# A hybrid encoder layer on one core: 64 of 512 prompt tokens leave the dense U products for gathered rows, and the top-k arithmetic is rewritten

## Chip, cores and metric

The kernel runs on one NeuronCore of a Trainium2 chip. The metric is the device time of one execution in microseconds. The engines are TensorE (PE, with its weight loads as PEld), VectorE (DVE), ScalarE (ACT), GpSimd (POOL) and SyncE (SP, which here only issues transfers); 16 DMA engines move the data.

## The reference, cut to what matters

One layer over 512 prompt tokens and 128 sample tokens: a mixer (attention and a state-space scan, not touched here) and then a feed-forward of 16384 one-neuron experts, picked per token by product keys:

```python
qh = (xb @ w_pq).reshape(PEER_BLOCK, PEER_HEADS, 2, PEER_HALF)
s = jnp.einsum('thcd,ckd->thck', qh, sub_keys).astype(jnp.float32)
s_top, i_top = lax.top_k(s, PEER_TOPK)                     # 16 of 128 keys, for 8 heads and 2 halves
cand = (s_top[:, :, 0, :, None] + s_top[:, :, 1, None, :]).reshape(PEER_BLOCK, PEER_HEADS, PEER_TOPK * PEER_TOPK)
best, ci = lax.top_k(cand, PEER_TOPK)
e = (jnp.take_along_axis(i_top[:, :, 0], ci // PEER_TOPK, axis=-1) * N_KEYS
     + jnp.take_along_axis(i_top[:, :, 1], ci % PEER_TOPK, axis=-1))
gw = jax.nn.softmax(best, axis=-1).reshape(PEER_BLOCK, PEER_HEADS * PEER_TOPK)
e = e.reshape(PEER_BLOCK, PEER_HEADS * PEER_TOPK)
act = jax.nn.gelu(jnp.einsum('tkd,td->tk', u_tab[e], xb).astype(jnp.float32)) * gw
return jnp.einsum('tk,tkd->td', act.astype(xb.dtype), v_tab[e])
```

A token uses 8 x 16 = 128 of the experts. All arrays are float32, 1024 wide.

## The kernel before

The mixer takes the first part of the span and the last stage of it, `mix`, writes the normed tokens h2 as a high and a low float32r part (`h2h`, `h2l`), keeps the 128 sample tokens also as rows, and makes the queries. Everything else is the function `experts`.

**U products.** For the 512 prompt tokens all 16384 experts are computed. A *block* is 128 experts: SP loads 512 KB of U (`u_raw`, a ring of two), ACT casts the high part (L1863), POOL subtracts it for the low part (L183, `split_low`), and PE runs 24 products of 128 columns of weights against 512 tokens (`hidden`, L1780: eight slices of 1024, times high-high, high-low, low-high). ACT applies gelu (L1869), and SP stores the 256 KB result to a scratch tensor HG. There are 128 blocks. The ring is short: block n's cast and subtraction wait until PE has done block n-2.

**Routing.** While the blocks run, five tiles of 128 tokens go through the top-k: round 0 is the sample tile, rounds 1 to 4 the prompt. PE makes the scores (L1768), ACT copies them, and DVE runs `top_k(r)`: searches over 128 scores (L1962 to L1974), 256 sums of pairs and searches over those (L1978 to L1995), then the key numbers of the 16 winners, which it finds by comparing with 0 to 15, multiplying by the key number and adding up (L2011, L2014, L2017: three passes of 2048 elements, twice). ACT's `weigh` does the exponential at a fixed place in its row of blocks. PE turns the picks by transposition (L1835) ahead of a round's last top block, ACT copies them (L1910), and DVE's `one_hots` makes from them, in 16 *steps* of 8 tokens, one-hot matrices (L2050, L2054). In each step PE runs one block and 8 tokens' products of one-hots (`token_step`, L1791), which give a token's weights as a 128 x 128 map, and ACT copies these out (L1924); each four steps it stores 2 MB of them to a scratch tensor G. The blocks are laid out by hand: 8 at the start, then for each round its top blocks (14, 12, 12, 12) and 16 steps, and 6 at the end.

**Sample tokens.** Their 128 x 128 experts are fetched as rows instead: POOL issues one indirect transfer of 128 rows (512 KB) per slot (L1665, `fetch`), two in each step, into a ring of four, and DVE multiplies and adds each with the token's own row (L2030). A fetch waits until the row that lay in its place has been used; everything behind it on POOL waits too.

**V products.** When all blocks are done, `weigh_values` multiplies HG by G, splits it and V, and PE runs 24 products of 512 columns per block again (L1799), 128 blocks, while POOL fetches the sample tokens' 128 V rows and DVE adds them.

## Time and profile before

| what | value |
|---|---|
| median of 3 runs | 2062.49 us (2058.31 to 2064.45) |
| the profiled execution | 2061.88 us, span 2059.9 us, mean granted clock 0.975 |
| PE / PEld busy | 1936.7 us (94%) / 1596.4 us (78%) |
| DVE / ACT / POOL busy | 1356.7 (66%) / 725.0 (35%) / 662.2 us (32%) |
| transfers | 488.20 MB, mean 237 GB/s |

The shares are means over the whole span; the U blocks run from 556 to 1349 us and the V blocks from there to about 2050 us. Matmuls are pipelined, so the mean time of one (about 390 ns for 512 columns) is longer than the distance from one to the next. A row of the timeline gives the start, the length, engine, line, operation and tile; what stands in brackets is idle time before it and what ended it.

### The profile page before, as it was taken

How to read it: one execution, taken by the hardware profiler on the slowest of the kernel's cores; microseconds unless marked ns; L12 is line 12 of the kernel's file. 1: busy time of each engine (PE TensorE's matmuls, PEld its weight loads, DVE VectorE, ACT ScalarE, POOL GpSimd, SP SyncE). 2: the span in 40 equal slices, each digit the busy share in tenths (PEclk: the TensorE clock that was granted, in tenths of full speed). 3: DMA queues.
4: the chain of work that ended last, by engine and by line, in shares of the span. 5: the costliest groups of instructions: out<-in, count | busy, mean ns of one | idle time of the engine just before them, and what ended most of it. 6: DMA issues, size and time to landing. Idle time of an engine off the chain costs nothing.

```text
span 2059.9 us, 28284 instructions
## 1 busy us (share of the span) xinstructions
PE 1936.7 (94%) x10429; PEld 1596.4 (78%) x10429; DVE 1356.7 (66%) x2426; ACT 725.0 (35%) x959; POOL 662.2 (32%) x471
## 2 busy tenths in 40 slices
PE   6999876596999999999999999999999999999998
PEld 4999444386888788888888878787888888888886
DVE  4243659464389779678777967247666666666666
ACT  3113117531233453455355345423223232323232
POOL 2001200010145665566466456333121222212121
PEclk9999989798999999999999999999999999999999
DMA  8336833621245797598489569889888888888882
GB/s 319 92 98 35 301 124 139 222 99 62 67 138 168 255 363 261 179 355 331 148 306 359 198 213 366 319 307 377 285 299 287 285 298 278 294 290 286 294 291 96
DMA packets 215791, 488.20 MB, mean 237 GB/s; under 512 B 31304, under 2 KB 99400, under 8 KB 210448
## 3 DMA queue, kind: packets, MB, share of 16 engines
q1 hardware_dynamic: 176096, 319.13, 47.7%
q0 software_dynamic: 36864, 134.23, 18.0%
q10 hardware_dynamic: 2736, 33.60, 4.0%
q8 instruction: 55, 0.90, 0.2%
q14 instruction: 40, 0.33, 0.0%
HBM read 410.07 MB, written 76.57 MB: 236 GB/s over the span
## 4 chain that ended last, share of the span: by engine, by line
PE 64%; DVE 4%; DMA 2%; SPq 1%; ACT 1%; POOL 1%; issue 0%; ACTq 0%; POOLq 0%; DVEq 0%
PE experts_ps L1799 32%; PE experts_ps L1780 29%; PE experts_ps L1791 3%; DMA u_raw<-in_uT 1%; SPq L1716 1%; PE experts_ps L1768 1%; POOL u_low L183 1%; ACT u_high L1863 0%; DVE oN L2014 0%; DMA s_vr<-in_v_tab 0%; DVE oN L2011 0%; DMA scratch_HG<-s_ar 0%; DVE picks L2017 0%; SPq L1713 0%; DVE itop L1965 0%
## 5 line engine op out<-in xcount | busy, mean ns | idle before, releaser
L1780 PE MATMUL experts_ps<-h2h,u_high 128*128 128x512 f32 x1024 | 409.3, 400 | 7.3 <-POOL u_low L183 7.3
L183 POOL TENSOR_TENSOR u_low<-u_raw,u_high 128x1024 fp32r<-128x1024 f32 x128 | 321.5, 2512 | 294.1 <-ACT u_high L1863 210.5
L1799 PE MATMUL experts_ps<-s_vh,s_ah 128*128 128x512 f32 x1024 | 399.1, 390 | 4.1 <-DVE s_al L2070 4.1
L1780 PE MATMUL experts_ps<-h2h,u_low 128*128 128x512 f32 x1024 | 400.6, 391 | 0.0
L1780 PE MATMUL experts_ps<-h2l,u_high 128*128 128x512 f32 x1024 | 399.6, 390 | 0.0
L1799 PE MATMUL experts_ps<-s_vl,s_ah 128*128 128x512 f32 x1024 | 398.8, 389 | 0.0
L1799 PE MATMUL experts_ps<-s_vh,s_al 128*128 128x512 f32 x1024 | 398.8, 389 | 0.0
L1665 POOL DMA_INDIRECT gather_rows<-in_v_tab,expert_index x128 | 158.7, 1240 | 516.7 <-DVE u_raw L2079 500.7
L1887 ACT CAST s_vh<-s_vr 128x1024 fp32r<-128x1024 f32 x128 | 134.8, 1053 | 460.1 <-PE experts_ps L1799 438.0
L2068 DVE TENSOR_TENSOR s_vl<-s_vr,s_vh 128x1024 fp32r<-128x1024 f32 x128 | 156.7, 1224 | 211.3 <-ACT s_vh L1887 211.3
L1780 PEld LDWEIGHTS experts_ps<-h2h,u_high 128*128 128x128 f32 x1024 | 192.9, 188 | 48.5 <-POOL u_low L183 10.9
L1799 PEld LDWEIGHTS experts_ps<-s_vh,s_ah 128*128 128x128 f32 x1024 | 192.6, 188 | 44.5 <-DVE s_al L2070 4.5
L1780 PEld LDWEIGHTS experts_ps<-h2h,u_low 128*128 128x128 f32 x1024 | 193.0, 188 | 41.9
L1799 PEld LDWEIGHTS experts_ps<-s_vh,s_al 128*128 128x128 f32 x1024 | 192.6, 188 | 40.0
L1799 PEld LDWEIGHTS experts_ps<-s_vl,s_ah 128*128 128x128 f32 x1024 | 192.5, 188 | 40.1
L1780 PEld LDWEIGHTS experts_ps<-h2l,u_high 128*128 128x128 f32 x1024 | 193.3, 189 | 38.4
L1869 ACT ACTIVATE s_ar<-experts_ps 128x512 f32<-128x512 f32 x128 | 76.5, 598 | 401.4 <-PE experts_ps L1780 401.3
L2079 DVE SCALAR_TENSOR_TENSOR u_raw<-gather_rows,slot_act,u_raw 128x1024 f32<-128x1024 f32 x126 | 160.9, 1278 | 0.0
L2030 DVE CUSTOM_DVE_ANT_0 gather_rows<-gather_rows,experts_ps 128x1024 f32<-128x1024 f32 x128 | 151.5, 1214 | 5.2 <-DMA gather_rows<-in_u_rows,expert_index 4.9
L1863 ACT CAST u_high<-u_raw 128x1024 fp32r<-128x1024 f32 x128 | 133.3, 1042 | 32.5 <-DMA u_raw<-in_uT 32.4
L1665 POOL DMA_INDIRECT gather_rows<-in_u_rows,expert_index x128 | 128.9, 1007 | 46.4 <-issue 21.1
L2050 DVE TENSOR_TENSOR s_vr<-iota,keyb 128x1024 f16<-128x1024 f16 x128 | 83.2, 691 | 91.8 <-PE experts_ps L1791 91.6
(367 smaller groups left out, 2618.0 us busy)
## 6 DMA issues: line engine op xcount, KB each, us to landing
u_raw<-in_uT SPq DMA_DIRECT2D x128, 512.0 KB, 4.2
s_vr<-in_v_tab SPq DMA_DIRECT2D x128, 512.0 KB, 4.5
scratch_HG<-s_ar SPq DMA_DIRECT2D x128, 256.0 KB, 4.7
scratch_G<-token_gates ACTq DMA_DIRECT2D x16, 2048.0 KB, 10.3
s_ar<-scratch_HG SPq DMA_DIRECT2D x128, 256.0 KB, 3.6
token_gates<-scratch_G SPq DMA_DIRECT2D x32, 1024.0 KB, 9.8
mod_first<-in_w_ada SPq DMA_DIRECT2D x4, 2048.0 KB, 9.8
wa_second<-in_w_ada SPq DMA_DIRECT2D x4, 2048.0 KB, 8.7
```

The costliest lines, as they stand in the source:

```text
L183: eng.tensor_tensor(self.low[:, s, :, :], self.raw[:, s, :, :], self.high[:, s, :, :].bitcast(F32), ALU.subtract).then_inc(self.low_done, 1)
L1665: pool.indirect_dma_start(rows[:, k % NGAT, :], None, T[table].rearrange("n p d -> (n p) d"), bass.IndirectOffsetOnAxis(index[:, k:k + 1], ...
L1780: mm = pe.matmul(hP[:, slot, :], w[:, slot, k, :], x[:, k, 0:SEQ], start=(k == 0 and w is u.high and x is m.h2h), stop=(k == KD - 1 and w ...
L1791: mm = pe.matmul(gP[:, v // 4, v % 4, :], hot[:, b, 0, v // 2, :, v % 2], whot[:, b, k, v // 2, :, v % 2], start=(k == 0), stop=(k == NW - 1))
L1799: mm = pe.matmul(yP[:, y, :], a[:, s, t * P:(t + 1) * P], v[:, s, d], start=(start and a is ah and v is vh), stop=(stop and v is vl))
L1863: act.copy(u.high[:, n % 2, :, :], u.raw[:, n % 2, :, :]).then_inc(u.high_done, 1)
L1869: act.activation(ga[:, n % 2, :], hP[:, n % 2, :], ACT.Gelu_apprx_tanh).then_inc(gelu_done, 1)
L1887: act.copy(vh[:, s, :], vr[:, s, :]).then_inc(vh_done, 1)
L2030: dve.tensor_tensor_reduce(row, row, h2S, 1.0, 0.0, ALU.mult, ALU.add, slot_h[:, k:k + 1]).then_inc(dot_done, 1)
L2050: dve.tensor_tensor(hot[:, b, c, :, :, :], spread(iota[:, :, :], 1, UN // 2), pairs(keyb[:, c, :], q), ALU.is_equal).then_inc(hot_done, 1)
L2068: dve.tensor_tensor(vl[:, s, :], vr[:, s, :], vh[:, s, :].bitcast(F32), ALU.subtract).then_inc(vl_done, 1)
L2079: dve.scalar_tensor_tensor(own[:, c, :], row, slot_a[:, k:k + 1], own[:, c, :], ALU.mult, ALU.add).then_inc(row_used, 1)
```

## The change

The last 64 prompt tokens take no part in the dense U products any more. `hidden` and its gelu run over 448 columns; the 64 columns of HG that are left are filled with ones once.

For these 64 tokens the experts' rows are gathered, two slots to a transfer (64 tokens x 2 = 128 rows), 64 transfers of 512 KB in all. Their tokens' rows of h2 are made in `mix` by 16 more transpositions and one more copy. DVE's products with them (`x_dots`) stand in six places of each of the rounds 2 to 4 (21, 21 and 22 of them), and POOL's fetches for them after fixed top blocks (`X_FETCH`: after block 5 two, 6 one, 8 two, 9 two, 11 two, 12 two, 13 three), seven of them being issued in the steps ahead. The ring of gathered rows has seven places instead of four, and up to four fetches stand in a step where two stood. The gelu, times the weight, of each of the 128 slots then goes into the token's weights, in three bfloat16 parts (three products per token instead of two), in eight steps at the very end.

Round 1 is now the last prompt tile, of which only its first 64 tokens have steps (8) of their own; round 4 ends with the 8 steps of the separate tokens (24). The top blocks are 11, 14, 14, 14, and 3 blocks stand at the end.

In `top_k`, only 80 sums of pairs that can hold a winner are searched instead of 256, the winners' places are worked out by eleven small operations on 128 elements, and the comparing and multiplying (L2168, L2173) run on float16 in pairs. ACT instead of DVE makes the float16 keys and the first part of the weights out of PSUM. The 15 parts of G that are stored first are loaded one step before the last one, and the sixteenth is copied inside SBUF; the split gated values lie in the U ring's memory.

```diff
+            pe.wait_ge(h_done, NT - 1)
+            pe.wait_ge(taken, NT)
+            for k in range(KD):
+                for q in range(XQ):
+                    mm = pe.matmul(tP[q * NX:(q + 1) * NX, k, :], h2[:, (NT - 2) % 2, k, P - NX:P], m.ident[:, :],
+                                   start=True, stop=True)
+            mm.then_inc(x_rows_made, 1)
+            pe.wait_ge(x_rows_taken, 1)
...
-NS_BLOCKS, TOPB, STEPB = 8, (0, 14, 12, 12, 12), 16
-END = NKEY - NS_BLOCKS - sum(TOPB) - ND * STEPB
+NX = 64
+NDENSE = SEQ - NX
+XQ = P // NX
+XSLOTS = H * TOPK // XQ
+NS_BLOCKS, TOPB = 8, (0, 11, 14, 14, 14)
 SLOTS = H * TOPK
 NGAT = 4
 UN = 8
 NW = 2
+STAIRS = ((0, 2, 16), (2, 2, 8), (4, 4, 4), (8, 8, 2))
+NCAND = sum(n * w for _, n, w in STAIRS)
+SNAP = 1.5 * 2.0 ** 23
 WEIGHT_UP = 2.0 ** 15
 EV = UN // 4
 STEPS = P // UN
 HS = HT // UN
 PER_STEP = SLOTS // (ND * STEPS)
+XS = NX // UN
+STEPB = (0, STEPS - XS, STEPS, STEPS, STEPS + XS)
+END = NKEY - NS_BLOCKS - sum(TOPB) - sum(STEPB)
+X_TURN = 9
+X_DOTS = {2: (3, 4, 4, 3, 3, 4), 3: (3, 4, 4, 3, 3, 4), 4: (3, 4, 4, 3, 4, 4)}
+X_FETCH = (5, 5, 6, 8, 8, 9, 9, 11, 11, 12, 12, 13, 13, 13)
+X_LATE = 4
+NGU = 7
+TILE = (NT - 1, ND - 1) + tuple(range(ND - 1))
...
+    u_ring = [rows[:, n, :] for n in range(NGAT)] + [vr[:, 2, :], vr[:, 3, :], ar[:, 0:2, :].rearrange("p a n -> p (a n)")]
...
+                def fetch_u(i):
+                    if i >= len(gathers):
+                        return
+                    kind, k = gathers[i]
+                    if i >= NGU:
+                        pool.wait_ge(dot_done, i - NGU + 1)
+                    if (kind, k) == ("x", 0):
+                        pool.wait_ge(x_moved, 16 * XQ)
+                    at = index[:, k:k + 1] if kind == "u" else x_index[:, k:k + 1]
+                    pool.indirect_dma_start(u_at(i), None, T["u_rows"].rearrange("n p d -> (n p) d"),
+                                            bass.IndirectOffsetOnAxis(at, 0)).then_inc(u_row[i % NGU], 16)
+
...
+                        for at in range(TOPB[r]):
+                            low(top_block(r) + at)
+                            for _ in range(X_FETCH.count(at)):
+                                fetch_u(asked)
+                                asked += 1
...
+                        for _ in range(min(X_LATE, done + (q + 1) * PER_STEP + NGU - asked)):
+                            fetch_u(asked)
+                            asked += 1
...
+                    if n - 1 == last_step - 1:
+                        sp.wait_ge(g_out[0], 8 * NHT)
+                        sp.wait_ge(g_out[1], 8 * NHT - 16)
+                        for g in range(2):
+                            load_g(g, g, NHT - 1)
...
-                            mm = pe.matmul(hP[:, slot, :], w[:, slot, k, :], x[:, k, 0:SEQ],
+                            mm = pe.matmul(hP[:, slot, 0:NDENSE], w[:, slot, k, :], x[:, k, 0:NDENSE],
...
+                        for k in range(3 if separate(n) else NW):
+                            one, weighted_one = (x_hot, x_whot(b, k)) if separate(n) else (hot, whot[:, b, k])
+                            mm = pe.matmul(gP[:, v // 4, v % 4, :], one[:, b, 0, v // 2, :, v % 2],
+                                           weighted_one[:, v // 2, :, v % 2], start=(k == 0),
+                                           stop=(k == (2 if separate(n) else NW - 1)))
...
+                        if r == ND and q == X_TURN:
+                            pe.wait_ge(x_weighted, 1)
+                            pe.wait_ge(t_taken, 2 * ND)
+                            pe.wait_ge(parts, ND)
+                            pe.transpose(tP[:, 0:P], x_act[:, :], m.ident[:, :]).then_inc(t_made, 1)
...
-                            act.copy(picksT[:, :, :].rearrange("p c t -> p (c t)"), tP[:, 0:3 * P]).then_inc(t_taken, 1)
+                            act.copy(keyb[:, :, :].rearrange("p c t -> p (c t)"), tP[:, 0:2 * P]).then_inc(t_taken, 1)
+                            act.activation(wb[:, 0, :], tP[:, 2 * P:3 * P], ACT.Copy, scale=WEIGHT_UP).then_inc(t_taken, 1)
...
+                    if n == NKEY - 2:
+                        gated_high(0, 0, True)
+                        value_high(1, 1, 16, True)
+                        gated_high(1, 1, True)
...
+                def x_dots(r, place_in_tile):
+                    for k in range(XSLOTS):
+                        begin = sum(sum(X_DOTS[o]) for o in X_DOTS if o < r) + sum(X_DOTS[r][:place_in_tile])
+                        if begin <= k < begin + X_DOTS[r][place_in_tile]:
+                            i = place["x", k]
+                            row = u_at(i)
+                            dve.wait_ge(u_row[i % NGU], 16 * (i // NGU + 1))
+                            dve.wait_ge(h2_rows, r + 1)
+                            dve.tensor_tensor_reduce(row, row, h2xP, 1.0, 0.0, ALU.mult, ALU.add, x_h[:, k:k + 1]
+                                                     ).then_inc(dot_done, 1)
...
+                    at = 0
+                    for i, n, width in STAIRS:
+                        to = cand[:, :, at:at + n * width].rearrange("p h (a b) -> p h a b", a=n)
+                        dve.tensor_tensor(to, spread(top[:, 0:NG:2, i:i + n], 3, width),
+                                          spread(top[:, 1:NG:2, 0:width], 2, n), ALU.add).then_inc(stepB, 1)
+                        at += n * width
...
+                        dve.tensor_tensor(hit[:, :, :, :], spread(by_pair(c), 2, TOPK), spread(iota_half[:, :, :], 1, P // 2),
+                                          ALU.is_equal).then_inc(stepC, 1)
+                        dve.wait_ge(stepC, c0 + (12 + 3 * c))
+                        of_head = hit[:, :, :, :].rearrange("p (h r) c w -> p h r (c w)", h=H)
+                        chosen = itopf[:, c:NG:2, :, :].rearrange("p h c w -> p h (c w)")
+                        dve.tensor_tensor(of_head, of_head, spread(chosen, 2, TOPK // 2), ALU.mult).then_inc(stepC, 1)
+                        dve.wait_ge(stepC, c0 + (13 + 3 * c))
+                        dve.tensor_reduce(picks[:, c, :, :].rearrange("p h (r w) -> p (h r) w", w=2),
+                                          hit[:, :, :, :].rearrange("p g c w -> p g w c"), AX, ALU.add).then_inc(stepC, 1)
+                        if c == 0 and r in X_DOTS:
+                            x_dots(r, 3)
+                    if r in X_DOTS:
+                        x_dots(r, 4)
...
+                def separate_one_hots():
+                    dve.wait_ge(x_kept, 3)
+                    for q in range(XS):
+                        n = ND * STEPS - XS + q
+                        b = n % 2
+                        dve.wait_ge(g_made, (n - 1) * EV)
+                        for c in (1, 0):
+                            dve.tensor_tensor(x_hot[:, b, c, :, :, :], spread(x_iota[:, :, :], 1, UN // 2),
+                                              pairs(x_key[:, c, :], q), ALU.is_equal).then_inc(hot_done, 1)
+                        dve.wait_ge(hot_done, n * 2 + 1)
+                        for k in range(3):
+                            op = dve.tensor_tensor(x_whot(b, k), x_hot[:, b, 1, :, :, :], pairs(x_wb[:, k, :], q), ALU.mult)
+                        op.then_inc(whot_done, 1)
+                        dots(n)
```

POOL's row at the end of round 1's steps, round 2's top blocks and its first steps, before (`u_low` is the subtraction of one block, `gather_rows` a fetch):

```order
L183 TENSOR_TENSOR u_low<-u_raw,u_high 128x1024
L1665 DMA gather_rows<-in_u_rows,expert_index 128x1024 x2
L183 TENSOR_TENSOR u_low<-u_raw,u_high 128x1024 x13
L1665 DMA gather_rows<-in_u_rows,expert_index 128x1024 x2
L183 TENSOR_TENSOR u_low<-u_raw,u_high 128x1024
```

The thirteen subtractions in a row are the twelve top blocks and the first step's. After the change, from top block 9 of round 2 to its second step (the ring's other places are in `s_vr` and `s_ar`; `x_index` marks rows of the 64 tokens):

```order
L183 TENSOR_TENSOR u_low<-u_raw,u_high 128x1024
L1736 DMA gather_rows<-in_u_rows,x_index 128x1024 x2
L183 TENSOR_TENSOR u_low<-u_raw,u_high 128x1024 x2
L1736 DMA gather_rows<-in_u_rows,x_index 128x1024 x2
L183 TENSOR_TENSOR u_low<-u_raw,u_high 128x1024
L1736 DMA s_vr<-in_u_rows,x_index 128x1024 x2
L183 TENSOR_TENSOR u_low<-u_raw,u_high 128x1024
L1736 DMA s_ar<-in_u_rows,x_index 128x1024
L1736 DMA gather_rows<-in_u_rows,x_index 128x1024 x2
L183 TENSOR_TENSOR u_low<-u_raw,u_high 128x1024
L1736 DMA gather_rows<-in_u_rows,expert_index 128x1024 x2
L1736 DMA s_vr<-in_u_rows,expert_index 128x1024 x2
```

Where nothing stood between the subtractions there are now two or three fetches, and where two stood in a step there are four.

DVE's row in `top_k(1)`, before, from the winners' places to the sum of weights (`oN` holds the comparison):

```order
L2005 CAST cabf<-cab 128x256
L2011 TENSOR_TENSOR oN<-cabf,iota 128x2048
L2014 TENSOR_TENSOR oN<-oN,itopf 128x2048
L2017 TENSOR_REDUCE picks<-oN 128x128
L2011 TENSOR_TENSOR oN<-cabf,iota 128x2048
L2014 TENSOR_TENSOR oN<-oN,itopf 128x2048
L2017 TENSOR_REDUCE picks<-oN 128x128
L2019 TENSOR_REDUCE zs<-best 128x8
```

The same place in `top_k(2)`, after (`x_h` marks the products with gathered rows):

```order
L2162 TENSOR_TENSOR cabf<-ci_exact,ci_shown 128x128
L2168 TENSOR_TENSOR oN<-cabf,iota_half 128x2048
L2173 TENSOR_TENSOR oN<-oN,itopf 128x2048
L2175 TENSOR_REDUCE picks<-oN 128x128
L2084 ISA s_ar,x_h<-s_ar,experts_ps 128x1024
L2084 ISA x_h 128x1
L2084 ISA gather_rows,x_h<-gather_rows,experts_ps 128x1024
L2084 ISA x_h 128x1
L2084 ISA gather_rows,x_h<-gather_rows,experts_ps 128x1024
L2084 ISA x_h 128x1
L2168 TENSOR_TENSOR oN<-cabf,iota_half 128x2048
L2173 TENSOR_TENSOR oN<-oN,itopf 128x2048
```

The passes keep their number, and three products of 1024 elements now stand between the first half's and the second's.

ACT's row from the gelu of the first block at the end to the first splits of V, before:

```order
L1869 ACTIVATE s_ar<-experts_ps 128x512
L1863 CAST u_high<-u_raw 128x1024
L1933 ACTIVATE slot_act<-slot_h 128x128
L1887 CAST s_vh<-s_vr 128x1024
L1869 ACTIVATE s_ar<-experts_ps 128x512
L1863 CAST u_high<-u_raw 128x1024
L1891 CAST s_ah<-s_ar 128x512
L1869 ACTIVATE s_ar<-experts_ps 128x512
L1863 CAST u_high<-u_raw 128x1024
L1869 ACTIVATE s_ar<-experts_ps 128x512 x2
L1887 CAST s_vh<-s_vr 128x1024
```

And after, from the last store of G:

```order
L2039 DMA scratch_G<-token_gates 128x4096
L2042 COPY token_gates<-token_gates 128x128 x2
L1968 ACTIVATE s_ar<-experts_ps 128x448
L1962 CAST u_high<-u_raw 128x1024
L1968 ACTIVATE s_ar<-experts_ps 128x448
L2048 ACTIVATE slot_act<-slot_h 128x128
L1986 CAST s_vh<-s_vr 128x1024
L1992 CAST s_ah<-s_ar 128x512
L1986 CAST s_vh<-s_vr 128x1024
L1992 CAST s_ah<-s_ar 128x512
L1968 ACTIVATE s_ar<-experts_ps 128x448
```

The splits of the first two V blocks now stand ahead of the last gelu, and only three blocks lie between the last store of G and the V products.

## Rows read from the trace of the kernel before

**Rows 1.** The page's first part: busy time of the engines.

```profile
PE 1936.7 (94%) x10429; PEld 1596.4 (78%) x10429; DVE 1356.7 (66%) x2426; ACT 725.0 (35%) x959; POOL 662.2 (32%) x471
```

**Rows 2.** The chain that ended last, U stage: start us, us, what.

```profile
556.30 43.55 PE experts_ps L1780 x192
...
608.75 5.47 PE experts_ps L1780 x24
...
618.66 3.12 DVE top L1962 x16
...
697.87 0.92 PE experts_ps L1791 x16
698.80 5.54 PE experts_ps L1780 x24
```

**Rows 3.** Windows: us, busy of five engines, PEclk, DMA share, GB/s.

```profile
640.00:684.00 44.00, 41.91 (x187) 34.11 (x185) 42.22 (x90) 15.56 (x20) 28.45 (x13) 1.00 0.59 185
684.00:789.00 105.00, 105.00 (x649) 86.20 (x648) 79.08 (x170) 56.18 (x65) 68.70 (x48) 1.00 0.92 336
789.00:850.00 61.00, 60.79 (x271) 49.65 (x269) 50.10 (x161) 21.15 (x26) 29.40 (x11) 1.00 0.54 178
```

**Rows 4.** DMA, 684 to 789 us: queue, packets, MB, share; one issue group.

```profile
q0 software_dynamic: 4597, 16.77, 42.9%
q1 hardware_dynamic: 4469, 12.08, 34.2%
q10 hardware_dynamic: 432, 6.29, 14.1%
...
gather_rows<-in_u_rows,expert_index POOLq DMA_INDIRECT x32, 7.1
```

**Rows 5.** Timeline of PE, query products with 320 columns, two per row.

```profile
496.29 0.46 PE L240 MATMUL pq_acc<-h2h,u_high 128*128 128x320 f32 x2
...
498.05 0.46 PE L240 MATMUL pq_acc<-h2h,u_high 128*128 128x320 f32 x2
```

**Rows 6.** Timeline of ACT, the cast behind block 9.

```profile
614.74 1.04 ACT L1863 CAST u_high<-u_raw 128x1024 fp32r<-128x1024 f32 x1
```

**Rows 7.** Timeline of DVE, top-k of round 2 and the step behind it.

```profile
781.65 3.19 DVE L1962 MAX8 top<-oN 128x8 f32<-128x128 f32 x16
...
801.03 0.29 DVE L1976 CAST itopf<-itop 128x256 f32<-128x256 uint32 x1
...
803.56 2.71 DVE L1983 MAX8 best<-oN 128x8 f32<-128x256 f32 x8
...
818.80 2.39 DVE L1997 COPY zs<-best 128x8 f32<-128x8 f32 x1
...
824.57 4.37 DVE L2014 TENSOR_TENSOR oN<-oN,itopf 128x2048 f32<-128x2048 f32 x1
828.97 2.29 DVE L2017 TENSOR_REDUCE picks<-oN 128x128 f32<-128x2048 f32 x1
...
855.83 1.28 DVE L2054 TENSOR_TENSOR whot<-s_vr,wb 128x1024 f16<-128x1024 f16 x2
857.03 1.22 DVE L2030 CUSTOM_DVE_ANT_0 gather_rows<-gather_rows,experts_ps 128x1024 f32<-128x1024 f32 x1
```

**Rows 8.** Timeline of POOL in the steps.

```profile
714.33 2.42 POOL L183 TENSOR_TENSOR u_low<-u_raw,u_high 128x1024 fp32r<-128x1024 f32 x1 [1.70 <-DVE whot L2054]
716.88 0.96 POOL L1665 DMA_INDIRECT gather_rows<-in_u_rows,expert_index  x1
718.15 0.94 POOL L1665 DMA_INDIRECT gather_rows<-in_u_rows,expert_index  x1 [0.30 <-issue]
```

**Rows 9.** Windows of PE alone: us, busy, PEclk, DMA share, GB/s.

```profile
1206.00:1212.00 6.00, 3.84 (x28) 0.94 0.64 183
1212.00:1218.00 6.00, 6.00 (x24) 0.77 0.96 341
...
1330.00:1345.00 15.00, 10.82 (x40) 0.89 0.69 207
```

More of the change, by code:

```diff
@@ L1913, in _ @@
                             take(1, 1)
-                    for q in range(STEPS):
+                    for q in range(STEPB[r]):
                         if q < 2 and r + 1 < NT:
                             take(r + 1, q)
-                        n, part, hf = (r - 1) * STEPS + q, (r - 1) * (P // HT) + q // HS, q // HS % 2
+                        n = first_step(r) + q
+                        part, hf = n // HS, n // HS % 2
                         gelu_and_split(step_block(r, q))
+                        if r == ND and q == X_TURN - 6:
+                            act.wait_ge(dot_done, place["x", XSLOTS - 1] + 1)
+                            act.activation(x_g[:, :], x_h[:, :], ACT.Gelu_apprx_tanh).then_inc(x_gelu, 1)
                         if q % HS == 0 and part >= 2:
@@ L2090, in _ @@
                     one_hots(r)
+                separate_one_hots()
                 weigh_values(0)
```

312 lines of the change are left out of this document (201 added, 111 removed).

## The prediction

> **What bounds the kernel now.** I read the page's first part, then the chain of waits, then windows of the U stage, then the transfers and the rows of single instructions. The first part says that PE is busy 94% of the span and no other engine over 78% [rows 1]. The chain through the U stage is almost nothing but PE's blocks, each of 24 products: 192 products, eight blocks, in 43.55 us, 5.44 each; 5.47 among the top blocks; 5.54 in a step, behind 0.92 us for the 16 token products (57.5 ns each) [rows 2]. So PE sets the time here, and it does so closely: in the 16 steps of round 1 it was busy 105.00 of 105.00 us, in the top blocks behind them 60.79 of 61.00 [rows 3]. But two others come near to it. In those steps the DMA engines were busy for 0.92 of the time, and in the top blocks DVE was busy for 50.10 of 61.00 us. The exception is round 1's picks, where PE lacks 2.1 of 44.00 us. I price what PE saves, and then what comes out late when PE needs less.
>
> **The dense products.** A product over 512 columns takes 5.47 / 24 = 228 ns. Twelve products over 320 columns start within 498.05 - 496.29 = 1.76 us (six rows of two), 147 ns each [rows 5]. So 192 columns less take 81 ns less, 0.42 ns a column, and a shorter product isn't held up by its weights. 64 columns are then 26.7 ns: a block becomes 4.84 us, in a step 4.90, and 128 blocks x 24 x 26.7 ns = **-81.9 us**. The V products keep 512 columns.
>
> **More for PE.** The third product of 64 tokens and 16 transpositions in `mix`: 80 x 57.5 ns = **+4.6 us**, all of it on PE's path. The ones in HG, the copies of h2 and the preloading of G lie beside PE work; I cost them at nothing, at most 2 us if the mixer's last stage waits for its copy.
>
> **Round 1's picks.** Block 9 ended at 608.75 + 5.47 = 614.22, and the top-k of round 1 began 4.4 us later, at 618.66 [rows 2]: it needs round 0's exponential, which ACT does at a fixed place in its row of blocks. That place stays. Ten blocks are shorter, so block 9 ends at 607.8 and the top-k begins at 612.2. Its length I work out from round 2's [rows 7]: the 128-wide searches ran from 781.65 to 801.03, 80 in 19.4 us, 0.24 each, and stay. The 256-wide ones took 40 in 818.80 - 803.56 = 15.2, 0.38 each; at a width of 80 the same line gives 0.19, 7.6 us. A cast of 0.3 and the shorter pair sums 0.9; eleven small operations 2.5 and the softmax's 1.2, at some 0.2 to 0.3 each. A pass over 2048 float32 took 2.29; two products of 1024 float16 took 1.28, so a half's comparing, multiplying and adding up is 1.28 + 1.28 + 2.29 = 4.85, twice. Sum 41.6. Two rows show waits inside such a top-k (2.39 for a copy of 8 numbers, 4.37 for a pass of 2.29); 3 us for these make 44.6, and the end 656.8. PE has 19 top and start blocks instead of 22 in all, the transposition ahead of the last: 8 blocks x 4.84 after block 9, at 646.5. So PE waits 10.3 where it lacked 2.1: **+8.2**. Bounds 0 (if the exponential weren't late) and 14.
>
> **The picks of rounds 2 to 4.** The transposition is due 13 x 4.84 = 62.9 us after a round's first top block. DVE's eleventh product needs the gather that POOL issues after the subtraction of top block 8. That subtraction waits for block 6 (a ring of two), 7 x 4.84 = 33.9, then 1.56 until the cast is done (614.74 + 1.04 against 614.22 [rows 6]) and 2.42 for itself [rows 8], with two issues near 1.27 us each: 38.2 to 39.4. A gather lands 7.1 us after its issue [rows 4], say 6.9: 45.1. Behind that row's arrival DVE still has its product and ten more, 11 at 1.2 (1.22 for one [rows 7]), both halves' passes and some 1.8 of small ones: 13.2 + 9.7 + 1.8 = 24.7. So the picks come at 69.8, 6.9 late, in round 4 with one more product 8.1: **+22**. Bounds: 0, if gathers come two us sooner or fewer products stand behind; 36, if a gather lands 5 us later while the engines are full.
>
> **The clock.** After PE stood for 2.16 of 6 us, the granted clock was 0.94 and in the next 6 us 0.77, at PE's full load [rows 9]: 6 x 0.06 + 6 x 0.23 = 1.7 us lost. Four such stalls: **+6.8**, bounds 0 and 10.
>
> **The transfers in the steps.** In round 1's 16 steps of before, gathers took 42.9% of the engines' 105 us (32 of them, 1.41 us each), loads of U and stores of HG 34.2% (2.24 a block), stores of G 14.1% (4.9 each) [rows 4]. After the change rounds 2 and 3 hold 16 blocks, 32 + 7 gathers, three stores: 35.8 + 55.0 + 14.7 = 105.5 us, where PE needs 105 - 16 x 0.64 = 94.8. Round 4 with 24 blocks: 53.8 + 67.7 + 24.5 = 146 against 145. So transfers become the end by 10.7 + 10.7 + 1 = 22.4. Part of it falls into the time in which PE waits for picks, or runs on into the top blocks (share 0.54 [rows 3]): I take **+14**, bounds 0 and 35. POOL, with four fetches at 1.27 and a subtraction, 7.5 us, is over a step's 5.82 in three or four steps of a round; that is in these bounds.
>
> At full share the 336 GB/s of [rows 3] become 365. The Trainium skill, "DMA: Bandwidth & Descriptors", section "Where 436 GB/s comes from", gives about 358 GB/s for traffic of one core with HBM. The trace agrees roughly; by the page's figure the two rounds' 38.9 MB take 108.7 us each, an estimate, 3.2 over the 105.5 above, and the sum would be 6 us later.
>
> **From U to V.** Between 1330 and 1345 PE lacked 4.2 of 15 us [rows 9]. The end is three blocks instead of six, with G loaded earlier and two V splits ahead of the last gelu. I take **+2**: -3 if the preload removes most of that idle time, +8 if three blocks no longer cover the loads.
>
> **Sum.** -81.9 + 4.6 + 8.2 + 22 + 6.8 + 14 + 2 = -24.3. The profiled execution took 2061.9 us, its span 2059.9; so 2037.6. The median of three runs is 0.6 higher: **2038**.
>
> **Rivals.** *B: PE stays the end.* The products hide beside top-k and the gathers run in the gaps; only round 1's picks wait. -81.9 + 4.6 + 8.2 + 1.7 + 2 = -65.4, 1997 (1988 to 2008). For it: DVE has 15 us less to do per top-k. Against: DVE was busy 50.10 of 61 us in round 2's top blocks and gets 21 products, 24 us, there, while those blocks get only 14 x 4.84 = 68 us.
>
> *C: transfers hold each step.* At 350 GB/s, between the 336 measured and the 365 above, rounds 2 and 3 move 35.25 + 7 x 0.524 = 38.9 MB in 111.2 us, 16.4 over PE each, round 4's 54.5 MB in 155.8, 10.8 over: 43.6 in place of 14, 2068 (2057 to 2077). For it: the share of 0.92. Against: that share included waits that PE never felt.
>
> *D: GpSimd's queue.* A fetch waits until the row in its place has been used, and the next subtraction, without which PE has no block, stands behind it. 42 fetches stand among top blocks and some 33 more than before in early steps. A wait of 24.3 / 75 = 0.32 us each takes the whole gain; the gap is small, since cast and subtraction take 1.56 + 2.42 of 4.84 us. At 1 us each 2113; I take 0.65, since a part falls into the stalls above: 2087, slower. For it: a product that DVE does late holds its place; against: seven places instead of four.
>
> *E: the shorter product isn't shorter*, because it waits for its weights: 2062 + 40. The 320-column rows speak against it.
>
> Of the waits inside top-k: a 4.37 us pass that alone takes 2.29 (2.08 more) stood beside POOL's subtraction [rows 7, 8]. The Trainium skill, "SBUF — State Buffer", section "Who interferes with whom", says that VectorE with two SBUF inputs and GpSimd hold one port pair in turn, for an instruction's whole length. The trace's two rows fit. By it each of some 13 more such operations per top-k would wait about 0.6 us (half the time, half a subtraction), an estimate: 8 us instead of 3, and 20 over the four picks, 2058.
>
> **How the numbers follow.** The forecast A, DVE and transfers each take back a part: 0.50, 2020 to 2058. B 0.19, C 0.16, D 0.13, E 0.02. A measurement here can tell 0.3%, 6 us, from no change. A and B are faster; C gives 0.06 faster, 0.06 the same, 0.04 slower; E and D are slower but for 0.01 that lies within. Faster 0.75, same 0.07, slower 0.18. The range 1990 to 2070 leaves out D and E (0.15) and some 0.05 of B and C.
>
> **What would show it.** Blocks of 4.84 us in the chain, or the first step is wrong. PE idle about 10 us ahead of round 1's transposition and 6 ahead of the others, released by ACT's copy after DVE's passes; none there means B. In rounds 2 and 3 a DMA share near 1.0 and PE idle for loads of U means A or C, by how much. PE waiting for subtractions while POOL waits for DVE means D. Granted clock under 0.9 behind each stall. Wrong altogether would be a change in the V stage of more than 8 us.

## Result and profile after

| | median (range, runs) | ratio to the kernel before |
|---|---|---|
| before | 2063.08 us (2058.14 to 2069.39, 13) | |
| after | 2074.52 us (2071.97 to 2080.1, 13) | 1.0056 [1.0043, 1.0069] |

The change makes the kernel 0.56% slower, 11.4 us; 24 us faster was forecast. The profiled execution took 2073.88 us, its span 2072.2, 12.3 more than before. The page's first part of after:

```profile
PE 1891.1 (91%) x10526; PEld 1617.6 (78%) x10526; DVE 1370.6 (66%) x2614; ACT 721.9 (35%) x971; POOL 722.2 (35%) x538
```

PE's busy time fell by 45.6 us against [rows 1], and the span still grew. Rows of the chain of waits of after (start us, us, what), to be read against [rows 2]:

```profile
557.54 39.78 PE experts_ps L1871 x192
...
660.32 7.11 PE experts_ps L1871 x24
...
669.15 4.85 PE experts_ps L1871 x24
674.01 0.95 PE experts_ps L1883 x16
...
682.54 4.91 PE experts_ps L1871 x24
...
699.36 10.58 DMA u_raw<-in_uT
709.96 1.06 ACT u_high L1962
```

Blocks are as forecast: 4.85 us among top blocks, 4.91 in a step, 0.95 for its token products. Two things weren't on the chain before: a block of 7.11 us (behind a wait, at granted clock 0.5), and a load of U that lands 10.58 us after its issue, behind a store of G. Such loads were nearly as slow before, but PE waited for no copy of ACT then. The 98 loads of U between 684 and 1300 us, before and then after:

```profile
DMA to landing us min/median/max: 3.4/4.3/10.4
```

```profile
DMA to landing us min/median/max: 3.4/5.1/11.7
```

With blocks of 512 columns a cast that came late for such a load still left ACT time enough; with 448 it doesn't (e4 and e7 below). What PE waited for from its first U product to the first V product (in all, times, longest), before and then after:

```profile
PE experts_ps L1780 <- POOL u_low L183: 7.3, 6, 2.9
...
PE experts_ps L1835 <- DVE picks L2024: 1.8, 1, 1.8
```

```profile
PE experts_ps L1928 <- DVE picks L2187: 40.9, 4, 10.7
PE experts_ps L1883 <- ACT token_gates L2035: 13.0, 19, 2.0
PE experts_ps L1871 <- POOL u_low L183: 11.8, 9, 6.2
```

In the wait for ACT, a copy of token maps stands behind a cast, and the cast behind a load of U: of the ten such waits of 0.3 us and more, each comes some 15 to 17 us after the issue of a store of G. To see where the 12.3 us come from I added up PE's instructions of that stretch, each from its start to the next one's start without idle time, and counted half of what they ran at granted clock 0.5 as lost to the clock:

| us | before | after | the best (below) |
|---|---|---|---|
| 3072 dense products, without what the clock lost | 709.2 | 634.6 | 635.4 |
| token products, scores, transpositions, the same | 70.7 | 80.9 | 82.1 |
| lost to the slow clock | 3.4 | 15.6 | 4.4 |
| PE idle | 9.0 | 69.4 | 21.8 |
| U stage | 792.3 | 800.5 | 743.8 |
| V products, first to last | 702.3 | 705.4 | 706.9 |

PE needs 74.6 us less for the dense products and gets none of it: 60.4 are now idle time, 12.2 the clock, 10.2 other work of its own. Why the picks come late is in DVE's timeline of round 2 (start us, us, engine, line, operation, tile, and in brackets the idle time before it and what ended it):

```profile
750.16 1.22 DVE L2084 CUSTOM_DVE_ANT_0 gather_rows<-gather_rows,experts_ps 128x1024 f32<-128x1024 f32 x1 [4.39 <-DMA gather_rows<-in_u_rows,x_index]
...
755.46 1.22 DVE L2084 CUSTOM_DVE_ANT_0 s_vr<-s_vr,experts_ps 128x1024 f32<-128x1024 f32 x1 [2.40 <-DMA s_vr<-in_u_rows,x_index]
...
765.98 1.22 DVE L2084 CUSTOM_DVE_ANT_0 s_vr<-s_vr,experts_ps 128x1024 f32<-128x1024 f32 x1 [9.29 <-DMA s_vr<-in_u_rows,x_index]
...
771.68 2.43 DVE L2153 SCALAR_TENSOR_TENSOR ci_exact<-ci_exact,ci_shown 128x128 f32<-128x128 f32 x1
...
776.68 3.31 DVE L2173 TENSOR_TENSOR oN<-oN,itopf 128x2048 f16<-128x2048 f16 x1
```

DVE stood 16.5 us (these three, and 0.44 once more) for rows of the 64 tokens that weren't there. Two operations with a long wait inside (2.43 where others of their kind take 0.29, 3.31 where the next takes 1.22) add 4.2. Both ran while POOL did a subtraction:

```profile
771.57 2.39 POOL L183 TENSOR_TENSOR u_low<-u_raw,u_high 128x1024 fp32r<-128x1024 f32 x1 [3.45 <-ACT u_high L1962]
...
776.33 2.58 POOL L183 TENSOR_TENSOR u_low<-u_raw,u_high 128x1024 fp32r<-128x1024 f32 x1
```

### The profile page after: what moved, and what is told of

It reads as the page before. It is cut to its first block, busy times and chain, and to the rows that moved or that the text cites. A ratio compares the mean times of both kernels' runs of the same rounds, so it can differ in the third digit from the quotient of the medians.

```text
span 2072.2 us, 28827 instructions
## 1 busy us (share of the span) xinstructions
PE 1891.1 (91%) x10526; PEld 1617.6 (78%) x10526; DVE 1370.6 (66%) x2614; ACT 721.9 (35%) x971; POOL 722.2 (35%) x538
## 4 chain that ended last, share of the span: by engine, by line
PE 44%; DMA 9%; DVE 9%; POOL 6%; issue 3%; ACT 2%; SPq 1%; DVEq 0%; POOLq 0%; ACTq 0%
PE experts_ps L1892 32%; PE experts_ps L1871 10%; DMA u_raw<-in_uT 7%; POOL u_low L183 4%; ACT u_high L1962 1%; PE experts_ps L1883 1%; DVE gather_rows L2084 1%; POOL gather_rows L1736 1%; DMA scratch_HG<-s_ar 1%; SPq L1793 1%; DVE oN L2173 1%; DVE s_vr L2219 1%; DVE whot L2223 1%; DMA s_vr<-in_u_rows,expert_index 1%; DVE oN L2168 1%
## 5 line engine op out<-in xcount | busy, mean ns | idle before, releaser
L1871 PE MATMUL experts_ps<-h2h,u_high 128*128 128x448 f32 x1024 | 389.1, 380 | 12.9 <-POOL u_low L183 11.8
L183 POOL TENSOR_TENSOR u_low<-u_raw,u_high 128x1024 fp32r<-128x1024 f32 x128 | 311.5, 2434 | 229.5 <-ACT u_high L1962 149.9
L1871 PE MATMUL experts_ps<-h2l,u_high 128*128 128x448 f32 x1024 | 379.3, 370 | 0.0
L1871 PE MATMUL experts_ps<-h2h,u_low 128*128 128x448 f32 x1024 | 378.7, 370 | 0.0
L1871 PEld LDWEIGHTS experts_ps<-h2h,u_high 128*128 128x128 f32 x1024 | 196.3, 192 | 33.9 <-POOL u_low L183 18.7
L1871 PEld LDWEIGHTS experts_ps<-h2h,u_low 128*128 128x128 f32 x1024 | 196.1, 191 | 16.5
L1968 ACT ACTIVATE s_ar<-experts_ps 128x448 f32<-128x448 f32 x128 | 69.9, 546 | 343.3 <-PE experts_ps L1871 336.4
L2035 ACT ACTIVATE token_gates<-experts_ps 128x512 f32<-128x512 f32 x128 | 132.2, 1144 | 0.0
L2266 DVE TENSOR_TENSOR s_ar<-s_ar,token_gates 128x512 f32<-128x512 f32 x128 | 87.6, 684 | 41.9 <-DMA s_ar<-scratch_HG 41.8
L2219 DVE TENSOR_TENSOR s_vr<-iota,keyb 128x1024 f16<-128x1024 f16 x112 | 75.2, 712 | 59.4 <-PE experts_ps L1883 59.1
## 6 DMA issues: line engine op xcount, KB each, us to landing
scratch_G<-token_gates ACTq DMA_DIRECT2D x16, 2048.0 KB, 11.8
```

What stands on the lines that cost most here:

```text
L183: eng.tensor_tensor(self.low[:, s, :, :], self.raw[:, s, :, :], self.high[:, s, :, :].bitcast(F32), ALU.subtract).then_inc(self.low_done, 1)
L1871: mm = pe.matmul(hP[:, slot, 0:NDENSE], w[:, slot, k, :], x[:, k, 0:NDENSE], start=(k == 0 and w is u.high and x is m.h2h), stop=(k == KD ...
L1968: act.activation(ga[:, n % 2, 0:NDENSE], hP[:, n % 2, 0:NDENSE], ACT.Gelu_apprx_tanh).then_inc(gelu_done, 1)
L2035: act.activation(Gs[:, hf * NKEY:(hf + 1) * NKEY, t:t + 4].rearrange("p j t -> p t j"), gP[:, e, :, :], ACT.Copy, scale=1.0 if separate(n) ...
L2219: dve.tensor_tensor(hot[:, b, c, :, :, :], spread(iota[:, :, :], 1, UN // 2), pairs(keyb[:, c, :], q), ALU.is_equal).then_inc(hot_done, 1)
L2266: dve.tensor_tensor(a, a, gr[:, g % 2, :, s * HT:(s + 1) * HT], ALU.mult).then_inc(weighted, 1)
```

## Experiments

Medians in us, and the ratio to the kernel before run on the same chip, with its interval. All start from the changed kernel, but for e7, which starts from the one before.

| | us | ratio |
|---|---|---|
| e1 rows asked for earlier | 2071.83 | 1.0039 [1.0021, 1.0057] |
| e2 exponential earlier | 2069.76 | 1.0039 [1.0027, 1.0050] |
| e3 both | 2067.85 | 1.0029 [1.0015, 1.0044] |
| e4 512 columns | 2103.41 | 1.0195 [1.0174, 1.0216] |
| e5 no gathered rows | 2023.23 | 0.9804 [0.9783, 0.9824] |
| e6 PE kept busy | 2073.33 | 1.0049 [1.0032, 1.0067] |
| e7 the kernel before with 448 columns | 2039.51 | 0.9876 [0.9848, 0.9904] |
| e8 e3, three rows ahead, three a step | 2043.71 | 0.9907 [0.9878, 0.9936] |
| e9 e3, three a step alone | 2086.51 | 1.0114 [1.0098, 1.0131] |
| e10 the best | 2020.35 | 0.9797 [0.9778, 0.9815] |
| e11 e10, G stored in halves | 2044.74 | 0.9909 [0.9889, 0.9929] |
| e12 e10 with 512 columns | 2061.38 | 1.0001 [0.9985, 1.0017] |

**e1, e2, e3: rows and exponential earlier.**

```diff
-X_FETCH = (5, 5, 6, 8, 8, 9, 9, 11, 11, 12, 12, 13, 13, 13)
+X_FETCH = (2, 2, 2, 4, 4, 5, 5, 7, 7, 7, 7, 11, 11, 12)      # e1, e3
-                        if r == 1 and at == 2:
+                        if r == 1 and at == 0:                # e2, e3
                             weigh(0)
```

> The 14 fetches of the separate tokens' rows among the top blocks of rounds 2 to 4 stand after top blocks 2 (three), 4 (two), 5 (two), 7 (four), 11 (two) and 12 (one) instead of 5 to 13; nothing else changes. Theory 1, rows asked for too late: in round 2 DVE waited 4.4 + 0.4 + 2.4 + 9.3 = 16.5 us for these rows before its picks, and PE then waited 10.6 us for the picks. With the rows in place DVE ends 16 us sooner, the waits of PE for picks in rounds 2 to 4 go (10.65 + 10.62 + 9.64) with some 5.5 us of slow clock behind them: 2074 - 36 = 2038 us. Theory 2, DVE is full: 17 products and the waits inside top-k leave the picks at least 5 us late in each round; 2058 or more. Theory 3, transfers: gathers asked for earlier only push the loads of U back; PE waits for subtractions instead, 2068 to 2078.

> Round 0's exponential on ACT stands ahead of the gelu of block 8 instead of block 10; nothing else changes. DVE waited 11.3 us for it before it began round 1's top-k. Theory 1, the fixed place: the top-k of round 1 begins 7 to 8 us sooner, when the scores are there, PE's wait for round 1's picks falls from 10.0 to 2 or 3 us, and 2.8 us of slow clock behind it go: 2064 us. Rival: the scores of round 1 come as late as the exponential did, or gathers that are now issued against earlier blocks take it back: 2072 to 2075.

> Both edits, the earlier fetches and the earlier exponential. If both causes are as in theory 1 and independent, the gains add: 2074 - 36 - 10 = 2028 us, faster than the kernel before by 1.7%. If DVE is full or transfers bind, 2050 or more.

e1 did to the picks what theory 1 said and hardly moved the time. PE's waits in e1:

```profile
PE experts_ps L1871 <- POOL u_low L183: 30.3, 15, 5.2
PE experts_ps L1883 <- ACT token_gates L2035: 15.1, 19, 2.7
PE experts_ps L1928 <- DVE picks L2187: 10.0, 1, 10.0
PE experts_ps L1883 <- DVE whot L2223: 4.5, 1, 4.5
```

The three waits for picks of rounds 2 to 4 are gone, 31 us; subtractions and one-hots take 23 more, and the clock loses 22.1 instead of 15.6. My theory 1 falls as a sum. Theory 3 had the time and the place, subtractions, but not the reason, loads of U: of the 30.3 us only 1.4 came behind a late cast. 18.9 came behind one-hots (by what POOL's subtraction had waited for), as here, at the start of round 4's steps (first POOL, then DVE):

```profile
1163.21 0.96 POOL L1736 DMA_INDIRECT gather_rows<-in_u_rows,x_index  x1
...
1178.29 2.35 POOL L183 TENSOR_TENSOR u_low<-u_raw,u_high 128x1024 fp32r<-128x1024 f32 x1 [10.40 <-DVE whot L2223]
```

```profile
1169.55 1.22 DVE L2084 CUSTOM_DVE_ANT_0 gather_rows<-gather_rows,experts_ps 128x1024 f32<-128x1024 f32 x1 [8.80 <-DMA gather_rows<-in_u_rows,x_index]
...
1187.07 1.22 DVE L2201 CUSTOM_DVE_ANT_0 gather_rows<-gather_rows,experts_ps 128x1024 f32<-128x1024 f32 x1 [7.72 <-DMA gather_rows<-in_u_rows,expert_index]
```

Round 4's last row is asked for at 1163.2, in the first step. DVE waits 8.80 us for it, with the one-hots of two steps queued behind. The second step's subtraction on POOL waits for that step's one-hots (10.40), and PE for the subtraction; then it repeats with rows of the sample tokens (7.72). That wait is written into the program, before and after: POOL does a step's subtraction, from the second step on, only when DVE has made that step's one-hots (`pool.wait_ge(whot_done, n + 1)`). No run leaves it out, so whether rows as late as these would hold PE without it is not shown. So a late row reaches PE on either of two ways: through the picks, or through one-hots and subtractions. That the wait for picks gave the rows of the first steps the time to land in the changed kernel is my reading; no run shows it by itself.

The other 10.0 us came right behind three or four fetches, POOL never idle, as behind top block 7 of round 2, where PE then waited 2.1:

```profile
756.86 1.33 POOL L1736 DMA_INDIRECT s_vr<-in_u_rows,x_index  x1 [0.31 <-issue]
758.20 5.01 POOL L183 TENSOR_TENSOR u_low<-u_raw,u_high 128x1024 fp32r<-128x1024 f32 x2
```

And one more thing came to light: DVE, no longer held by rows, stood 23.3 us in rounds 2 to 4 for the exponential at its fixed place on ACT, where it had stood none.

e2's edit took 4.8 us by the medians and 3.5 by the ratios, whose intervals overlap; some half of what was expected at most. Top-k of round 1 then waits for its scores, and 5.2 us of the 10.0 stay (e3's trace). e3 came to 2067.9, where the sum of both gains was to give 2028.

**e4, e7: the saving on PE alone, undone and by itself.**

```diff
-   mm = pe.matmul(hP[:, slot, 0:NDENSE], w[:, slot, k, :], x[:, k, 0:NDENSE],     # e4
+   mm = pe.matmul(hP[:, slot, :], w[:, slot, k, :], x[:, k, 0:SEQ],
-   mm = pe.matmul(hP[:, slot, :], w[:, slot, k, :], x[:, k, 0:SEQ],               # e7, in before
+   width = SEQ if n < 2 else SEQ - 64
+   mm = pe.matmul(hP[:, slot, 0:width], w[:, slot, k, :], x[:, k, 0:width],
```

> The dense products run over all 512 columns again (the results of the last 64 aren't used), all else as after the change: the saving on PE is undone alone. It adds 3072 x 24.2 ns = 74.6 us to PE. Theory 1, picks come late because rows are asked for behind subtractions that run at PE's pace: the fetch after top block 8 then comes some 5 us later and the picks with it, so only about 3 us of each wait for picks go, and the 25 us of waits in the steps go almost all: 2074 + 75 - 9 - 22 - 8 = 2110 us. Theory 2, picks come late because DVE is full, at its own pace: the waits for picks shrink by 8 us each and their slow clock goes too: 2074 + 75 - 32 - 22 - 8 = 2087.

> The kernel before, with 448 instead of 512 columns in the dense products of all blocks but the first two (the last 64 tokens' results are left out), nothing else changed: the saving on PE alone. PE needs 126 x 24 x 24.2 ns = 73 us less. Theory 1, the waits come from the work that was added: round 1's picks come 6 us later against PE, those of rounds 2 to 4 some 3, clock 3, steps 8: 2063 - 73 + 6 + 9 + 3 + 8 = 2016 us. Theory 2, the kernel before was already near its other limits, so the faster PE waits for top-k and transfers whatever is added: 2035 or more.

e4 came between its two theories, nearer to the first: picks are tied to PE's pace in part (the waits for them fall from 40.9 to 28.8), and the waits for ACT vanish. e7 decides more, for theory 2: with nothing added, the kernel before gains 22 of 73 us. PE's waits in e7:

```profile
PE experts_ps L1781 <- POOL u_low L183: 19.8, 12, 4.4
PE experts_ps L1792 <- ACT token_gates L1925: 13.1, 24, 1.5
PE experts_ps L1836 <- DVE picks L2025: 9.9, 1, 9.9
```

The 13 us for ACT, the 10 for round 1's picks and a part of the subtractions are the price of a PE that needs less time, not of the gathered rows. Most of the subtractions' 19.8 come behind a late cast here (15.6), not behind one-hots or fetches.

**e5: no gathered rows.**

```diff
-X_DOTS = {2: (3, 4, 4, 3, 3, 4), 3: (3, 4, 4, 3, 3, 4), 4: (3, 4, 4, 3, 4, 4)}
-X_FETCH = (5, 5, 6, 8, 8, 9, 9, 11, 11, 12, 12, 13, 13, 13)
+X_DOTS = {2: (0,) * 6, 3: (0,) * 6, 4: (0,) * 6}
+X_FETCH = ()
...
-                            act.wait_ge(dot_done, place["x", XSLOTS - 1] + 1)
-                            act.activation(x_g[:, :], x_h[:, :], ACT.Gelu_apprx_tanh).then_inc(x_gelu, 1)
+                            act.wait_ge(x_kept, 2)
+                            act.activation(x_g[:, :], x_weight[0:P, 0:XSLOTS], ACT.Gelu_apprx_tanh).then_inc(x_gelu, 1)
```

> The 64 gathers of the separate tokens' rows and DVE's 64 products with them are left out (their activations are taken from the weights instead); all other work of the change stays. Theory 1, what takes the saving back is the gathered rows, on whichever of DVE, GpSimd's queue and the transfers they press: the waits for picks in rounds 2 to 4 (30.9), 5.5 of slow clock behind them, most of the waits for subtractions (12.1) and a third of those for ACT in the steps go; round 1's 10.0 and its clock stay: 2074 - 31 - 5.5 - 10 - 4 = 2024 us. Theory 2, the rest of the change (third product, the new top-k, the order of the rounds, fetches four to a step) is as much to blame: 2045 or more.

2023.2 us, as theory 1 said to a microsecond: the rows, with DVE's 64 products on them, cost 51 us. That the sum came out so closely is in part luck: the waits for ACT, of which a third was to go, stayed at 12.6. What the rows hold up is taken up in e8 to e10.

**e6: PE kept busy ahead of the picks.**

```diff
+WARM = 40
...
+                            pe.wait_ge(u.high_done, n + 1)
+                            pe.wait_ge(s_taken, 2 * r + 2)
+                            for _ in range(WARM):
+                                pe.matmul(bank[:, 1, :], u.high[:, n % 2, 0, :], m.h2h[:, 0, 0:SEQ], start=True, stop=True)
                             pe.wait_ge(stepC, (r + 1) * NCC)
```

> Ahead of each of the four waits for picks PE runs 40 products of 512 columns into a bank that nobody reads (some 8.5 us of the 10 that it would wait); all else as after the change. The slow clock behind the four waits cost 2.8 + 1.8 + 1.4 + 2.4 = 8.3 us in the trace. Theory 1, the clock is a loss of its own: it goes, 2066 us. Theory 2, what PE wins there it loses again to transfers and to GpSimd's queue, which catch up while PE is slow: 2072 to 2075.

Theory 2: no change against 2074.5. Windows of after behind two waits for picks (us, PE busy, PEclk, DMA share, GB/s) show what was to be won:

```profile
660.00:665.00 5.00, 5.00 (x16) 0.50 0.00 0
...
795.00:800.00 5.00, 5.00 (x20) 0.68 0.99 362
```

In e6 the granted clock is 1.00 behind these waits, but subtractions cost 17.7 us instead of 11.8, and slow stretches come behind those and behind waits for ACT: what the clock loses falls from 15.6 to 12.3 in all. (The traced run of e6 took 2077.5, its slowest.)

**e8, e9: which of rows and queue.** e8 starts from e3:

```diff
-X_FETCH = (2, 2, 2, 4, 4, 5, 5, 7, 7, 7, 7, 11, 11, 12)
+X_FETCH = (2, 2, 2, 4, 4, 5, 5, 7, 7, 7, 7, 10, 11, 11, 13, 13, 13)      # e8; e9 has e3's
-X_LATE = 4
+X_LATE = 3                                                               # both
```

> The kernel with earlier fetches and earlier exponential (2067.9 us), and three fetches of the sample tokens' rows moved from the first steps of rounds 2 to 4 to behind top block 13, at most three fetches in a step instead of four. In that kernel PE waited 30.7 us for subtractions and 5.4 for one-hots, nearly all at the last top block and in the first three steps, where GpSimd's row has four fetches between subtractions. Theory 1, GpSimd's queue: two thirds of this go, with 4 us of slow clock: 2043 to 2050 us. Theory 2, transfers bind in the first steps, whoever issues them: 2062 or more.

> The kernel with earlier fetches and earlier exponential (2067.9 us), with at most three fetches in a step instead of four, and none moved ahead of the steps: one of the two things in which the kernel with three rows ahead (2043.7 us) differs. Theory 1, the number of fetches between two subtractions is what stops PE: most of the gain comes with three a step, 2045 to 2053 us. Theory 2, it is that rows come late for DVE in the first steps (its one-hots, and with them subtractions, stand behind the products with them): three a step bring them later still, 2065 or more.

e8 gained 24 us on e3, in the range I gave for GpSimd's queue; but that reason was wrong, and the range was met by luck. PE's waits for subtractions right behind fetches hardly fell (10.1 us in e3, 9.6 in e8); those behind one-hots did (18.7 to 5.1). And in e9 fewer fetches in a step, without rows ahead, cost 19 us. POOL in e9 in round 2's second step:

```profile
795.33 0.94 POOL L1736 DMA_INDIRECT s_vr<-in_u_rows,expert_index  x1 [0.30 <-issue]
804.39 2.35 POOL L183 TENSOR_TENSOR u_low<-u_raw,u_high 128x1024 fp32r<-128x1024 f32 x1 [8.12 <-DVE whot L2223]
```

POOL doesn't stand in a queue of fetches here, it stands 8.12 us idle for DVE's one-hots, and PE's waits for subtractions are 49.8 us, 40.7 of them behind one-hots (14.8 and 5.1 in e8; the traced run of e9 took 2098.0, 11.5 over its median). In these two runs a row mattered more by when it landed than by its 1.25 us on POOL.

**e10, e11: rows in time everywhere.** From e8:

```diff
-X_FETCH = (2, 2, 2, 4, 4, 5, 5, 7, 7, 7, 7, 10, 11, 11, 13, 13, 13)
+X_FETCH = (2, 2, 3, 4, 4, 5, 5, 7, 7, 8, 8, 10, 11, 11, 12, 13, 13)
-NS_BLOCKS, TOPB = 8, (0, 11, 14, 14, 14)
+NS_BLOCKS, TOPB = 7, (0, 12, 14, 14, 14)
-                        if at == TOPB[r] - 3:
+                        if at == TOPB[r] - (4 if r == 1 else 5):
                             weigh(r)
```

e11 has besides, in place of one store of G every four steps:

```diff
+                        def store_g(part, rows):
+                            act.dma_start(T["G"][part_of[part]][rows], Gs[rows, part % 2 * NKEY:(part % 2 + 1) * NKEY, :]
+                                          ).then_inc(g_out[part % 2], 16)
+                        if q % HS == 0 and part:
+                            store_g(part - 1, slice(P // 2, P))
                         if q % HS == HS - 1:
...
-                            act.dma_start(T["G"][part_of[part]], Gs[:, hf * NKEY:(hf + 1) * NKEY, :]).then_inc(g_out[hf], 16)
+                            store_g(part, slice(0, P // 2))
...
```

> From the kernel with three rows ahead (2043.7 us): never more than two fetches between subtractions of top blocks but for the last one's, round 4's last row of the separate tokens asked for one block sooner; one block moved from the start to round 1's top blocks, so that its scores come 4.9 us sooner; the exponentials two blocks sooner in rounds 2 to 4 (DVE waited 6.8 us for one there). Theory 1, the queue and the fixed places: of 5.2 us before round 1's picks 1.6 stay, of 14.9 for subtractions some 5, and 4 us of slow clock go: 2043.7 - 3.6 - 10 - 4 = 2026 us. Theory 2, the transfers now bind, and blocks saved there are lost in the steps: 2038 or more.

> The same, and each store of G (2 MB every four steps) goes out in two halves of 64 partitions, one step apart. In all kernels with 448 columns PE loses 12.6 to 15.1 us in the steps to ACT, whose cast waits there for a load of U that took 10 to 11 us behind a store of G (5 otherwise). Theory 1, the burst: half of these 13 us go, 6 us less than the kernel without it. Theory 2, the sum of bytes in the steps binds: no change within 2 us.

e10 is 2.0% faster than the kernel before, and by the medians 2.6% faster than the changed one (2020.35 against 2074.52). Its 23 us over e8 come from three edits at once, and no run separates them: DVE stands no more for exponentials in rounds 2 to 4 (22.8 us in e8), at most three fetches stand between subtractions (1.7 us of PE's waits behind them, 9.6 in e8), and round 1's scores come sooner. PE's waits:

```profile
PE experts_ps L1883 <- ACT token_gates L2035: 13.5, 21, 2.1
PE experts_ps L1892 <- DVE s_al L2272: 9.5, 3, 4.6
PE experts_ps L1871 <- POOL u_low L183: 5.0, 10, 2.5
...
PE experts_ps L1928 <- DVE picks L2187: 0.3, 1, 0.3
```

What is left among the U products is mostly the wait for ACT, behind the stores of G; at the start of the V products PE now waits 9.5 us for DVE's split of the gated values (4.1 before, 7.7 in the changed kernel). e11 meant to soften the stores and cost 24 us; its waits for ACT are 23.3. The transfers from 800 to 900 us (queue, packets, MB, share of 16 engines), first e10's, then e11's; q10 holds the stores of G:

```profile
q0 software_dynamic: 4529, 16.46, 42.7%
q1 hardware_dynamic: 4656, 12.74, 36.5%
q10 hardware_dynamic: 576, 8.39, 20.4%
```

```profile
q10 hardware_dynamic: 560, 7.34, 25.9%
```

20.4 us of the engines for 8.39 MB is 2.4 us a MB, 25.9 for 7.34 is 3.5: a store of half of the partitions took more than half of the engines' time. Neither theory had this. That it is what cost the 24 us is likely by the waits, not shown alone; whether a burst of the same cost could be softened stays open.

**e12: e10 with 512 columns**, by e4's edit.

> The kernel with rows in time (2020.4 us) with the dense products over all 512 columns again (the results of the last 64 aren't used). PE's saving of 74.6 us is undone in it; in the changed kernel itself undoing it cost only 29 us (2103.4 against 2074.5), since 45 us of it went into waits and clock. Theory 1, where the rows stand decides how much of the saving is real: with rows in time most of it is, and undoing it costs 60 us or more, 2078 to 2090 us (13.5 us of waits for ACT in the steps go with it). Theory 2, the transfers or other engines bind and the faster PE never gets over half of it: 2055 or less.

Between the theories: undoing the saving costs 41 us (29 in the changed kernel). PE's waits in the whole U stage:

```profile
PE experts_ps L1871 <- POOL u_low L183: 1.5, 1, 1.5
PE experts_ps L1892 <- DVE s_al L2272: 0.6, 1, 0.6
```

At 512 columns, with rows in time, PE waits 2.1 us in all, and all the rest of the change costs nothing against the kernel before (1.0001). Of the 71 us by which its dense products are longer than e10's (706.2 against 635.4), 41 then arrive: in e10 some 20 us more are idle time, mostly that for ACT, 6 are in token products, 3 in the clock.

## Why the prediction was wrong

What failed is the price of what comes late when PE needs less. The prediction took 57.6 us back from a saving of 81.9; 86.8 were taken back from 74.6, and the sum changed its sign. The mechanisms of its case A were there, the waits for loads of U not quite where it put them. Every price but that of round 1's picks was too low; the largest miss is the picks of rounds 2 to 4, and the deeper one that the prices were added up as if each stood alone.

| step | forecast | measured |
|---|---|---|
| dense products | -81.9 | -74.6 |
| more for PE | +4.6 | +10.2 |
| round 1's picks | +8.2 | 10.0 - 1.8 = +8.2 |
| picks of rounds 2 to 4 | +22 | +30.9 |
| clock | +6.8 | +12.2 |
| transfers in the steps | +14 | 13.0 + 12.9 - 7.4 = +18.5 (12.9 and 7.4: subtractions, with gaps under 0.15 us) |
| start, U to V, V | +2 | +6.8 (1.0 + 2.7 + 3.1) |
| sum | -24.3 | +12.2 |

- **Dense products.** A block fell by the forecast amount in undisturbed stretches, but over all 3072 products it is 24.2 ns each, not 26.7 (709.2 and 634.6 us above). The 26.7 itself is a slip: the prediction's rows give (228 - 147) / 192 x 64 = 27.0, 1 us more in the sum.
- **More for PE.** 64 third products are right. The other 1024 token products take 62 ns instead of 56; e7, where only the columns changed, has 60, and e4 and e12 with 512 columns 58. Most of it stands at two places of a step: from the 8th product to the 9th, ahead of which PE waits for ACT's copies (81 ns in the mean, 56 before), and from the 16th on to the next block (82, 30 before). So these look like waits that the profile doesn't show as idle time.
- **Round 1's picks: right, and in its parts.** The top-k took 44.5 us (44.6 forecast) and its beginning and the transposition both came some 3 us later than forecast. But its lower bound, 0 if the exponential weren't late, was wrong: with the exponential early 5.2 us stay (e3).
- **Picks of rounds 2 to 4: the term that failed by most, 8.9 us.** The row after top block 8 landed 46.4 us after round 2's first top block began (765.98 - 719.59; 45.1 forecast), but behind it DVE took 28.7 us, not 24.7: the two long operations above. I had 3 us for such waits in round 1's top-k and none here. The Trainium skill's rule on the shared port ("SBUF — State Buffer", section "Who interferes with whom"), which I had weighed, fits these rows too: each of the two operations ends only when POOL's subtraction is over. The 8 us per top-k that I estimated by it were too many: 2.1 in round 1, 4.2 in round 2.
- **Clock.** 8.3 us behind the four waits for picks, near the forecast; the rest is at the start of U and behind waits that I had priced without it.
- **Transfers.** A little over, and not where I put it: the loads of U behind stores of G (13.0), and subtractions of the first steps.
- **The terms were not independent**, and this the prediction got wrong in kind. It took picks, queue and transfers as separate prices, and rival D as another case. e1 took the picks' 31 us away and 2.7 of them arrived; e6 took the clock's 8 behind the picks away and at most 1.2 did. Two causes stand behind most of the waits. One is late rows: e5 prices the rows at 51 us, and e8 and e10, which keep them and ask for them at other places, get 31 and 54 back (both with earlier exponentials, too, which by themselves gave at most 5 in e2). The other is the slack that the saving used up: see the last point. Rival D named the right place, the first steps and the subtraction, and half of the reason: of the 11.8 us of waits for subtractions in the changed kernel 4.3 came right behind two to four fetches, and 7.1 behind one-hots, 6.2 of it with a late row ahead of them. Ring places were not what POOL waited for there.
- **PE as the bound.** "PE sets the time, and closely" was true of the kernel before, and two engines near it were named. How near, e7 shows: by itself the saving would have brought 22 us. B (1997 us) was out of reach for this schedule. With another one the same work came to 2020 (e10), 12 over B's range.

## What to carry to other kernels

Before pricing work that is taken off the bounding engine, ask what it would wait for if nothing else changed: here that alone took 51 of 73 us (e7). Waits that follow from one late resource aren't a sum; removing the visible one uncovers the next, so move the resource (ask for a row as soon as its place is free, and look at what stands behind its consumer in every queue) rather than its consumer. And choose a fetch's place in a queue by landing time against need first, and then by how many instructions it puts between two others that PE needs: both cost here.
